# A linear recurrence's gate sums: the running total moved into row 0 of a tile, two TensorE steps reordered

### What is the reference?

```python
def rms_norm(x, w):
    xf = x.astype(jnp.float32)
    y = xf * lax.rsqrt(jnp.mean(xf * xf, axis=-1, keepdims=True) + NORM_EPS)
    return (y * w.astype(jnp.float32)).astype(x.dtype)
...
def hgrn2_mixer(q, f_pre, i_in, g, lb, norm_w):
    # chunks of 64 tokens, 4 heads of 128
    f = lb + (1.0 - lb) * jax.nn.sigmoid(f_pre.astype(jnp.float32))
    log_f = jnp.log(f)
    k = 1.0 - f
...
    def step(state, inp):
        qb, kb, vb, lfb = inp
        b = jnp.cumsum(lfb, axis=2)
        inter = jnp.einsum('bhtk,bhkv->bhtv', qb * jnp.exp(b), state)
        diff = b[:, :, :, None, :] - b[:, :, None, :, :]
        decay = jnp.exp(jnp.where(causal[None, None, :, :, None], diff, -jnp.inf))
        a = jnp.einsum('bhtk,bhsk,bhtsk->bhts', qb, kb, decay)
        intra = jnp.einsum('bhts,bhsv->bhtv', a, vb)
        b_last = b[:, :, -1:, :]
        new_state = (jnp.exp(b_last[:, :, 0, :])[..., None] * state
                     + jnp.einsum('bhsk,bhsv->bhkv', kb * jnp.exp(b_last - b), vb))
        return new_state, inter + intra
...
# fox_mixer: softmax(q.k/8 + c_t - c_s) v over 8 heads of 64, q and k RMS-normed,
# c the running sum of log_sigmoid(f_logit + f_bias)
...
def reference(...):
        h = rms_norm(x, norm1_w[l])
        proj = jnp.einsum('bsd,dc->bsc', h, w_in[l])
        hq, hf, hi, hg, fq, fk, fv, ff = jnp.split(proj, SPLIT_POINTS, axis=-1)
        o_a = hgrn2_mixer(hq, hf, hi, hg, lbs[l], hgrn_norm_w[l])
        o_b = fox_mixer(fq, fk, fv, ff, fox_f_bias[l], q_norm_w[l], k_norm_w[l])
        mix = jnp.concatenate([o_a, o_b], axis=-1)
        x = x + jnp.einsum('bsc,cd->bsd', mix, w_out[l])
        h2 = rms_norm(x, norm2_w[l])
        u = jax.nn.relu(jnp.einsum('bsd,df->bsf', h2, w_up[l]))
        x = x + jnp.einsum('bsf,fd->bsd', u * u, w_down[l])
```

### What was edited?

The matrix `carry` is `later` with its first row set to ones. The first row of `later` is zero, since no token of a tile has its first token behind it; so row 0 of `lnf` can carry the total of all newer tiles, which `carry` adds to every output row. `carry_total` on VectorE writes it there: row 0 of the sums of the tile before plus the logarithm of that tile's first row, which ScalarE takes a second time into `first`. `all_of_tile` and its matrix go, and the bank starts afresh for each tile. The total between the own tiles is now turned to one column for each head by four matmuls with one row of weights and a single moving column, and `decay_between` goes. `high_logs` now waits for `carry_total` and stands behind `probs(h, 1)` or `high_probs(h, 4, 5)`. On TensorE `gather(s - 2)` moves behind `half(HF, s, 0)`, and the last `sums` behind two scores. In the first pass VectorE makes `carry` with two operations in place of one.

```diff
         self.later, self.later_r = sb("later", [P, P]), sb("later_r", [P, P], F32R)
-        self.upto_r, self.ones = sb("upto_r", [P, P], F32R), sb("ones", [P, P])
+        self.ones = sb("ones", [P, P])
+        self.carry_r = sb("carry_r", [P, P], F32R)
         self.beyond, self.beyond_r = sb("beyond", [P, P]), sb("beyond_r", [P, P], F32R)
...
         sigmoid(HF0, 1, within.f_tok[:, 1], f_sig, 1)
-        act.wait_ge(c.dve_made, 8)
+        act.wait_ge(c.dve_made, 9)
         nc.scalar.copy(ff_hi_at, c.ff).then_inc(ff_hi, 1)
...
             nc.vector.tensor_copy(dst[:], src[:]).then_inc(c.dve_made, 1)
-        nc.vector.tensor_tensor(c.upto_r[:], c.ones[:], c.later[:], ALU.subtract).then_inc(c.dve_made, 1)
+        nc.vector.tensor_copy(c.carry_r[:], c.later[:]).then_inc(c.dve_made, 1)
+        dve.wait_ge(c.dve_made, 4)
+        nc.vector.tensor_copy(c.carry_r[0:1, :], c.ones[0:1, :]).then_inc(c.dve_made, 1)
         dve.wait_ge(c.small_in, 16)
...
         nc.vector.tensor_tensor(c.ff, c.ff, c.w1[:].unsqueeze(2).broadcast_to([P, DT, FH]), ALU.mult).then_inc(c.dve_made, 1)
-        dve.wait_ge(c.dve_made, 8)
+        dve.wait_ge(c.dve_made, 9)
         cut_lo(nc, dve, c, FQ)
...
 
-    totals, between = sb("totals", [P, HH, P], over="p", skip=4 * (ROW_AT[1] + S)), sb("between", [P, HH])
+    first, between = sb("first", [1, 2, BANK], over="p", skip=4 * (ROW_AT[1] + S)), sb("between", [P, HH])
 
...
          "t_hi", "t_lo", "pv_done", "o_copied", "fold_ready", "folded", "recip_done", "fin"))
-    total_ready, total_read, newer_read, between_step = (sem(n) for n in ("total_ready", "total_read", "newer_read", "between_step"))
+    first_done, carried, total_ready, total_read, newer_read = (sem(n) for n in (
+        "first_done", "carried", "total_ready", "total_read", "newer_read"))
     (s0_done, s1_done, rec_ready, rec_squared, rec_summed, rec_root, mixed, mt_ready, mt_hi_done, mt_lo_done, x_in, w2_in, added,
...
                 act.wait_ge(lnf_lo_done, s)
+                if s >= 2:
+                    act.wait_ge(carried, s - 1)
+                nc.scalar.activation(first[0:1, s % 2], f[0:1, :], ACT.Ln).then_inc(first_done, 1)
                 nc.scalar.activation(lnf[:], f[:], ACT.Ln).then_inc(ln_done, 1)
...
             act.wait_ge(total_ready, 1)
-            nc.scalar.activation(totals[:].rearrange("p h e -> p (h e)"), e_ps[:], ACT.Exp).then_inc(total_read, 1)
+            nc.scalar.activation(between[:], e_ps[:, 0:HH], ACT.Exp).then_inc(total_read, 1)
             act.wait_ge(state_done, BETWEEN)
...
                 act.wait_ge(e_ready, s)
+                if s >= 1:
+                    act.wait_ge(carried, s)
                 nc.scalar.copy(lnf_hi[:, s % 2], lnf[:]).then_inc(lnf_hi_done, 1)
...
                 exponent(s - 1)
+                probs(h, 1)
                 if s > 0:
                     high_logs(s)
-                probs(h, 1)
             else:
...
                     exponent(s - 1)
-                high_logs(s)
                 if s == EARLIER - 1:
...
                 high_probs(h, 4, 5)
+                high_logs(s)
         h = FH - 1
...
 
-        def decay_between():
-
-            dve.wait_ge(total_read, 1)
-            nc.vector.tensor_tensor(totals[:], totals[:], c.ident[:].unsqueeze(1).broadcast_to([P, HH, P]), ALU.mult).then_inc(between_step, 1)
-            dve.wait_ge(between_step, 1)
-            nc.vector.tensor_reduce(between[:], totals[:], AX.X, ALU.add).then_inc(between_step, 1)
+        def carry_total(s):
+
+            if 1 <= s < EARLIER:
+                dve.wait_ge(e_done, s)
+                dve.wait_ge(first_done, s)
+                so_far = first[0:1, (s - 1) % 2]
+                if s == BETWEEN:
+                    nc.vector.tensor_tensor(so_far, e_ps[0:1, :], so_far, ALU.add).then_inc(carried, 1)
+                else:
+                    dve.wait_ge(ln_done, s + 1)
+                    nc.vector.tensor_tensor(lnf[0:1, :], e_ps[0:1, :], so_far, ALU.add).then_inc(carried, 1)
 
...
             dve.wait_ge(s1_done, HH)
-            dve.wait_ge(between_step, 2)
+            dve.wait_ge(total_read, 1)
             for h in range(HH):
...
                 score(h, 5)
-                if s == BETWEEN + 1:
-                    decay_between()
+                carry_total(s)
             else:
...
                     cut_lo(nc, dve, c, OUT0, (1,))
+                carry_total(s)
                 low_probs(h, 4, 5)
...
                 pe.wait_ge(lnf_lo_done, s + 1)
+                fresh = s in (0, BETWEEN)
                 if s == BETWEEN:
...
                     pe.wait_ge(e_done, s)
-                    all_of_tile(s - 1)
-                nc.tensor.matmul(e_ps[:], c.later_r[:], lnf_hi[:, s % 2], start=s in (0, BETWEEN), stop=False, skip_group_check=True)
-                nc.tensor.matmul(e_ps[:], c.later_r[:], lnf_lo[:, s % 2], start=False, stop=True, skip_group_check=True).then_inc(e_ready, 1)
-
-        def all_of_tile(s):
-
-            for part in (lnf_hi, lnf_lo):
-                m = nc.tensor.matmul(e_ps[:], c.upto_r[:], part[:, s % 2], start=False, stop=False, skip_group_check=True)
-            return m
+                after = c.later_r if fresh else c.carry_r
+                nc.tensor.matmul(e_ps[:], after[:], lnf_hi[:, s % 2], start=True, stop=False)
+                nc.tensor.matmul(e_ps[:], after[:], lnf_lo[:, s % 2], start=False, stop=True).then_inc(e_ready, 1)
 
...
 
-            pe.wait_ge(e_done, BETWEEN)
-            all_of_tile(BETWEEN - 1).then_inc(total_ready, 1)
+            pe.wait_ge(carried, BETWEEN)
+            for h in range(HH):
+                m = nc.tensor.matmul(e_ps[:, h:h + 1], first[0:1, (BETWEEN - 1) % 2, h * P:(h + 1) * P], c.ones[0:1, 0:1], start=True, stop=True)
+            m.then_inc(total_ready, 1)
 
...
 
-        pe.wait_ge(c.dve_made, 7)
+        pe.wait_ge(c.dve_made, 8)
         for s in range(EARLIER):
             h = s // 2
-            gather(s - 2)
             if s > 2:
                 half(HF, s, 0)
+            gather(s - 2)
             if s == 0:
...
         gather(EARLIER - 2)
-        sums(EARLIER - 1)
         turn_mix(0)
...
         scores(h, 0, 1)
+        sums(EARLIER - 1)
         turn_mix(1)
```

### What did one profiled run look like?

How to read it: one execution, slowest core, us unless ns; L and a number is a source line. 1 busy time by engine, 2 the same in 40 slices (tenths; PEclk the granted TensorE clock), 3 DMA queues, 4 the chain that set the end, 5 groups by cost and what they waited for, 6 DMA issues and landing times.

```text
span 770.1 us, 11375 instructions; the slowest of 8 cores (761.1 to 770.1 us)
## 1 busy us (share of the span) xinstructions
PE 747.8 (97%) x4415; PEld 653.6 (85%) x4415; DVE 444.8 (58%) x708; ACT 389.3 (51%) x574; POOL 158.3 (21%) x201
## 2 busy tenths in 40 slices
PE   4998999999999999999999999999999999999998
PEld 3877999898989887788888878888879899988996
DVE  3788556757575573554645455364876774644631
ACT  4656354444443264565657575657544763544430
POOL 1011437525343302132231313231300000000000
PEclk9889989999999999999999999999999899999999
DMA  8964484454445496547508150715337767556511
GB/s 236 325 200 139 112 257 137 146 142 141 135 136 151 104 291 182 151 122 220 159 20 227 34 150 29 177 40 169 105 112 195 238 224 219 167 181 189 170 61 54
DMA packets 57829, 120.32 MB, mean 156 GB/s; under 512 B 4016, under 2 KB 32944, under 8 KB 55856
## 3 DMA queue, kind: packets, MB, share of 16 engines
q1 hardware_dynamic: 57776, 119.59, 53.1%
HBM read 104.83 MB, written 14.75 MB: 155 GB/s over the span
## 4 chain that ended last, share of the span: by engine, by line
PE 83%; DVE 8%; DMA 3%; ACT 2%; issue 1%; POOL 1%; SPq 0%; DVEq 0%; ACTq 0%; POOLq 0%
PE banks L113 19%; PE banks L115 19%; PE banks L114 19%; DMA raw<-in_weights 3%; PE banks L1862 3%; PE banks L1859 3%; PE banks L1861 3%; PE banks L1760 2%; PE banks L1774 2%; PE banks L527 2%; PE banks L1781 2%; DVE w_lo L258 1%; PE banks L1727 1%; PE banks L1751 1%; PE banks L1748 1%
## 5 line engine op out<-in xcount | busy, mean ns | idle before, releaser
L113 PE MATMUL banks<-w_hi,x_hi 128*128 128x512 f32 (+1 forms) x632 | 228.5, 362 | 1.2 <-DVE x_lo L310 0.6
L115 PE MATMUL banks<-w_hi,x_lo 128*128 128x512 f32 (+1 forms) x632 | 223.7, 354 | 0.0
L114 PE MATMUL banks<-w_lo,x_hi 128*128 128x512 f32 (+1 forms) x632 | 223.4, 353 | 0.0
L113 PEld LDWEIGHTS banks<-w_hi,x_hi 128*128 128x128 f32 x632 | 121.4, 192 | 16.7 <-DVE a_v L1490 1.0
L115 PEld LDWEIGHTS banks<-w_hi,x_lo 128*128 128x128 f32 x632 | 121.0, 191 | 17.2
L114 PEld LDWEIGHTS banks<-w_lo,x_hi 128*128 128x128 f32 x632 | 121.3, 192 | 14.9
L253 DVE TENSOR_TENSOR w_lo<-raw,w_hi 128x1024 fp32r<-128x1024 f32 x48 | 56.4, 1220 | 26.8 <-ACT w_hi L238 26.6
L238 ACT CAST w_hi<-raw 128x1024 fp32r<-128x1024 f32 x48 | 48.1, 1047 | 28.7 <-PE banks L115 17.7
L305 ACT CAST x_hi<-x_raw 128x1024 fp32r<-128x1024 f32 (+1 forms) x34 | 33.8, 995 | 46.4 <-PE banks L115 38.9
L310 DVE TENSOR_TENSOR x_lo<-x_raw,x_hi 128x1024 fp32r<-128x1024 f32 (+1 forms) x34 | 48.2, 1418 | 8.7 <-ACT x_hi L305 8.7
L1284 POOL TENSOR_TENSOR a_kd<-a_key,a_kd 128x512 f32<-128x512 f32 x14 | 18.1, 1290 | 142.8 <-ACT a_kd L1331 142.8
(11 more groups left out here) (244 smaller groups left out, 1638.9 us busy)
## 6 DMA issues: line engine op xcount, KB each, us to landing
raw<-in_weights SPq DMA_DIRECT2D x95, 512.0 KB, 6.3
x_raw<-in_x_t SPq DMA_DIRECT2D x30, 512.0 KB, 5.4
p_x_tok<-in_x_tok SPq DMA_DIRECT2D x16, 512.0 KB, 6.6
keys<-p_turned SPq DMA_DIRECT2D x16, 512.0 KB, 3.8
a_cb<-gate_sums SPq DMA_DIRECT2D x8, 1024.0 KB, 7.1
kst<-keys SPq DMA_DIRECT2D x14, 512.0 KB, 6.9
r_spare<-in_weights SPq DMA_DIRECT2D x9, 512.0 KB, 13.1
values<-p_v_stage SPq DMA_DIRECT2D x16, 256.0 KB, 3.2
```

The costliest lines, as they stand in the source:

```text
L113: nc.tensor.matmul(out, l_hi, r_hi, start=first, stop=False)
L114: nc.tensor.matmul(out, l_hi, r_lo, start=False, stop=False)
L115: return nc.tensor.matmul(out, l_lo, r_hi, start=False, stop=last)
```

### How fast was the old version?

| | us |
|---|---|
| median of 3 runs | 769.92 (768.11 to 769.93) |
| the profiled execution's own time | 771.79 |
| its span, on core 0 | 770.1 |
| spans of all cores | 761.1 to 770.1 |
| TensorE (PE) busy in the span | 747.8 (97%) |
| VectorE (DVE) busy | 444.8 (58%) |
| ScalarE (ACT) busy | 389.3 (51%) |
| GpSimd (POOL) busy | 158.3 (21%) |

### What was expected?

TensorE was taken as the bound, busy 39.3 to 40.0 us of every 40 in the second pass; -5.6 - 0.7 + 0.3 + 1.1 = -4.9 us gave 765.0 us, between 761.8 and 768.8.

### Did it help?

New time over old: 0.9954, so close to no change.

The kernel after the change takes 765.53 us, the median of six runs, beside 769.09 us for the kernel before in the same six rounds: a ratio of 0.9954, with a 95% interval from 0.9942 to 0.9966. That is 3.6 us off, with 2.6 to 4.5 us in the interval. The profiled execution after took 765.63 us for a span of 763.9 us, on core 6.

The account below looks back on a forecast made before the run.

Parts of the forecast that it names:

- 22 matmuls out of eleven tiles: TensorE's bound stretch of the second pass: each 128x512 sums matmul removed saves 0.235 us, -5.2 us for these.
- the gather behind half a projection: TensorE, second pass: gathering keys later takes away the one wait for the decayed key, 0.7 us.
- the total between, two matmuls out, four small ones in: TensorE, between the own tiles: two 128x512 matmuls leave, four one-column matmuls cost perhaps 0.3 us; net -0.2 us.
- the end of the second pass: After the last tiles' sums: work on VectorE (about 0.5 us) and ScalarE (some 0.6 us) gives back 1.1 us.
- The new row addition on VectorE: At the second pass's end: it stands ahead of the low parts and costs about 0.5 us.
- The other item: At the second pass's end: later last sums delay ScalarE's last exponent and the turned mix's low part, some 0.6 us.
- The ring through four engines: Every tile, second pass: in-order queues might make 13 sums wait 0.8 us each, giving 775.4 us; slower had chance 0.08.

### Why was the prediction right, and which of its terms were mis-sized?

The main cause of the measured 3.6 us is that 22 matmuls of 128x512 left a stretch in which TensorE is the only bound. With those 22 run again, and nothing else different from the kernel after the change, the stretch from the first tile's sums to the recurrence's first matmul with the state grew from 227.2 to 232.3 us: 5.1 us, 0.23 us each, which is the step from one such matmul to the next in the chain of waits and not the 0.39 us that a row of the table of instructions gives as a duration. The forecast of 765.0 us, in a range from 761.8 to 768.8, took this step rightly, and the measured 765.53 us lies within it. That the two times are only 0.5 us apart is in part luck: forecast was a gain of 4.9 us on 769.92 us, measured was one of 3.6 us on 769.09 us, since the kernel before took 0.8 us less in the six rounds than in the three that the forecast started from.

The terms, in us, as they were put ahead and as the traces and runs have them. The forecast's 5.6 us for 24 matmuls are split here into 22 of eleven tiles and two of the total between the own tiles; what was found is counted up to the hidden layers:

| term | forecast | found |
|---|---|---|
| 22 matmuls out of eleven tiles | -5.2 | -5.1, by putting them back |
| the gather behind half a projection | -0.7 | -0.9, by moving it alone |
| the total between, two matmuls out, four small ones in | -0.2 | about +0.7 |
| the end of the second pass | +1.1 | +1.9 |
| sum | -4.9 | -3.4 |

Two terms were too kind, 0.9 us and 0.8 us.

*The four matmuls of the total between* the own tiles, each with one moving column, were put at 0.3 us. On the chain after the change they (L1726) take 0.98 us, and the first score behind them (L1759) 0.43 us:

```profile
432.74 0.98 PE banks L1726 x8
433.71 0.43 PE banks L1759
```

In the kernel before, on core 5, the two matmuls that they replaced (L1710) took 0.52 us, and the same score (L1748) 0.23:

```profile
429.19 0.52 PE banks L1710 x2
429.71 0.23 PE banks L1748
```

The four stand in the trace as eight instructions, 0.12 us each. So 0.46 us of the 0.7 us are the matmuls themselves and 0.2 us that first score; the remaining 0.1 us lies ahead of the next sums. (The 0.7 us is taken from starts: 19.51 us between the sums of those two tiles, where a tile without the total has 18.14; before it was 18.76, where 18.13 would be had without it.) That the late score came from the small matmuls alone was not tried.

*The end of the second pass* was named as the place where something would be given back, and it was, but one of its two items was wrong. The new row addition on VectorE ahead of the low parts of the probabilities: expected 0.5, and with the addition moved ahead of VectorE's read of the last value projection 0.6 us came back, so this was right. The other item was that the last sums, put behind two scores, would let the last exponent on ScalarE start later and so make the low part of the turned mix late, by 0.6 us. This did not happen. ScalarE did come later, but its high part of that mix was still done 0.4 us before VectorE reached the low part (1.2 us in the kernel before), and VectorE reached it 4.2 us earlier than before when both are counted from the first sums, as much as its neighbours gained. Instead there were two other losses. The last sums cost nothing before, since TensorE was waiting for the low parts of the probabilities anyway; put behind two scores they run where it does not wait, 0.47 us by the chain of waits (read from the trace; moving them back alone was not tried). And their later place moved the last exponent, the last decayed key and so GpSimd's last subtraction of values 0.8 us later against the work around them, with VectorE's 128x128 multiplication running into it: 1.40 us for what takes 0.29 us elsewhere. With GpSimd's two pieces exchanged, so that the values are cut ahead of the key, the multiplication took 0.29 us and the hidden layers began 0.8 us earlier. So the time between the recurrence and the hidden layers was lost to two engines meeting, not to ScalarE's queue.

The Trainium skill, page "SBUF — State Buffer", section "SBUF: two separate sides", says that a VectorE instruction with two SBUF inputs and a GpSimd instruction that reads SBUF exclude each other for the whole instruction. The traces agree: the multiplication (both inputs in SBUF) ended 0.14 us behind GpSimd's subtraction, and the addition just before it, with one input in PSUM, took its 0.29 us in the middle of that subtraction.

*The ring through four engines* (sums, exponent, row addition, high part, low part, next sums) was the way to the other side: 13 sums late by 0.8 us each, 775.4 us. It did not close. No wait of TensorE for the low parts of the logarithms is listed between 290 and 580 us. The wait for the row addition fell on ScalarE, which stood still for it for 3.0 us on average in five of the odd tiles (15.2 us), and this reached nothing that TensorE needed: away from the total between, one tile's sums follow the last one's by 16.22 and 18.14 us in turn, where it was 16.67 and 18.61 us before, less by the two matmuls alone.

### What carries over to other kernels?

Where one engine is busy for the whole of a stretch, an instruction removed from it is worth its spacing on the chain (here 0.235 us forecast and 0.23 us found); the work that the same edit moved onto the other engines cost nothing there that could be measured. The losses sit at the seams: at a stage's end look through each piece that the edit makes later, also on an engine that is far from busy, and ask which instruction on the critical chain will then meet it. Price small matmuls by their count as well as by their columns: here eight instructions with one moving column took 0.98 us, and one with 512 takes 0.23 us.

### What did the runs show of the hardware?

Two operations on one partition took about as long as on 128. The logarithm of one row of 512 took 0.632 us on ScalarE; the whole tile's took 0.632 us in the kernel before and 0.614 us right behind the row's in the kernel after. VectorE's addition of one row of 512, with one input in PSUM, took 0.672 us, and its 128x512 subtraction with one input in PSUM (the low parts of the probabilities) 0.681 us on average. The tile `first` after the change (ns minimum/median/maximum):

```profile
L1331 ACT ACTIVATE a_first<-a_f x14: 630/632/633, 299.1 to 526.1; 1x512 f32<-1x512 f32 x14
L1553 DVE TENSOR_TENSOR a_lnf<-banks,a_first x12: 667/672/675, 325.6 to 533.9; 1x512 f32<-1x512 f32 x12
...
L1726 PE MATMUL banks<-ones,a_first x8: 245/245/266, 432.7 to 433.5; 1*128 1x1 f32 x8
```

A float32 matmul with one row of weights and a single moving column was two instructions, each 0.12 us behind the last on the chain (0.98 us for eight), about half of the 0.23 us of a 128x512 one.

VectorE's 128x128 multiplication with both inputs in SBUF took 0.29 us, and 1.39 to 1.41 us on all eight cores where it started 1.1 us into GpSimd's subtraction of 2.4 us.
